# Warm-up products on TensorE, an earlier second weight piece, and another order of the start in a hybrid decoder layer on 8 cores

**Trace summary.** The page is one execution under the profiler, slowest core; times in us unless marked ns, Lnnn a source line. Parts: engine busy times, 40 slices in busy tenths (PEclk is TensorE's granted clock), DMA queues, the critical chain, the costliest instruction groups (busy, mean ns, idle before and its releaser), DMA issues.

```text
span 349.9 us, 4082 instructions; the slowest of 8 cores (343.4 to 349.9 us)
## 1 busy us (share of the span) xinstructions
PE 324.0 (93%) x1424; PEld 205.4 (59%) x1424; DVE 273.1 (78%) x412; ACT 220.1 (63%) x321; POOL 61.3 (18%) x90
## 2 busy tenths in 40 slices
PE   0799899999999999799997999999899999999994
PEld 0225489989899855255664555555455555555562
DVE  1362962998989886989829998995788989899961
ACT  2452922814723699684468555654599999999851
POOL 0000248912985000700000320100000000000010
PEclk9969989998999999899999999999999999999999
DMA  7999990702301569995999889799999999999701
GB/s 190 275 337 330 251 332 26 254 0 81 163 0 37 206 208 273 299 361 202 296 308 337 311 273 317 259 336 267 317 320 328 342 340 340 342 335 341 273 1 33
DMA packets 15252, 86.10 MB, mean 246 GB/s; under 512 B 2572, under 2 KB 3940, under 8 KB 5689
## 3 DMA queue, kind: packets, MB, share of 16 engines
q1 hardware_dynamic: 13652, 82.41, 71.4%
q10 hardware_dynamic: 1579, 3.43, 3.3%
HBM read 84.22 MB, written 1.61 MB: 245 GB/s over the span
## 4 chain that ended last, share of the span: by engine, by line
PE 56%; DVE 15%; ACT 14%; issue 8%; DMA 4%; SPq 1%; ACTq 0%; DVEq 0%
PE ps L998 26%; PE ps L1024 10%; ACT w_hi_part L516 7%; PE ps L980 7%; DVE w_lo L319 7%; DMA work<-in_x_pre 4%; PE ps L1058 2%; DVE more_lo L319 2%; PE ps L1132 2%; PE ps L1020 2%; PE ps L1038 1%; SPq L360 1%; DVE cscr L1405 1%; DVE work L1578 1%; ACT tok L814 1%
## 5 line engine op out<-in xcount | busy, mean ns | idle before, releaser
L319 DVE TENSOR_TENSOR w_lo<-w_raw,w_hi_part 128x1536 fp32r<-128x1536 f32 (+1 forms) x59 | 119.8, 2045 | 18.7 <-ACT w_hi_part L516 18.6
L516 ACT ACTIVATE w_hi_part<-w_raw 128x1536 fp32r<-128x1536 f32 (+1 forms) x59 | 98.8, 1688 | 19.9 <-PE ps L998 12.9
L998 PE MATMUL ps<-w_hi_part,br 128*70 128x512 f32 x234 | 67.6, 427 | 0.0
L998 PE MATMUL ps<-w_hi_part,xs_main 128*70 128x512 f32 (+1 forms) x172 | 54.7, 458 | 0.0
L998 PEld LDWEIGHTS ps<-w_hi_part,br 128*70 128x70 f32 x234 | 32.0, 140 | 27.1 <-issue 10.7
L1024 PE MATMUL ps<-xs_pre,w_hi_part 128*128 128x390 f32 x160 | 41.8, 342 | 0.6 <-DVE work L1394 0.6
L980 PE MATMUL ps<-w_raw,xs_f 128*128 128x512 f32 (+1 forms) x64 | 34.1, 651 | 8.0 <-DVE xs_f L1289 8.0
L998 PEld LDWEIGHTS ps<-w_hi_part,xs_main 128*70 128x70 f32 (+1 forms) x172 | 28.4, 169 | 20.4 <-issue 10.1
L319 DVE TENSOR_TENSOR more_lo<-more_raw,w_hi_part 128x1536 fp32r<-128x1536 f32 (+1 forms) x12 | 23.6, 1977 | 10.6 <-ACT w_hi_part L516 10.5
L1024 PEld LDWEIGHTS ps<-xs_pre,w_hi_part 128*128 128x128 f32 x160 | 29.3, 189 | 1.2 <-DVE work L1394 1.0
L1024 PE MATMUL ps<-xs_pre,w_lo 128*128 128x390 f32 x80 | 27.2, 340 | 0.0
(11 more groups left out here) (243 smaller groups left out, 447.9 us busy)
## 6 DMA issues: line engine op xcount, KB each, us to landing
w_raw<-in_weights SPq DMA_DIRECT2D x62, 1024.0 KB, 13.3
more_raw<-in_weights SPq DMA_DIRECT2D x12, 1024.0 KB, 11.6
work<-in_x_pre SPq DMA_DIRECT2D x1, 1560.0 KB, 13.1
w_raw<-in_weights SPq DMA_DIRECT2D x4, 256.0 KB, 6.3
gates<-in_b_gate ACTq DMA_DIRECT2D x1, 840.0 KB
rows<-in_rows SPq DMA_DIRECT2D x1, 536.0 KB, 28.4
h_pre<-in_x_main SPq DMA_DIRECT2D x1, 512.0 KB, 5.8
b_tok<-in_state_ssm ACTq DMA_DIRECT2D x1, 512.0 KB, 10.7
```

The lines of the kernel that those rows point to most:

```text
L319: e.tensor_tensor(w_part(u, 1)[:, cols], raw(u)[:, cols], w_part(u, 0)[:, cols].bitcast(F32), ALU.subtract).then_inc(w_lo_done, 1)
L516: act.activation(w_part(u, 0)[:, cols], raw(u)[:, cols], ACT.Copy).then_inc(w_hi, 1)
L998: mm = pe.matmul(acc[ACC[name]][0:lhs.shape[-1]], lhs, w_part(u, wp)[:, j * BANK:(j + 1) * BANK], start=(k == 0 and (wp, xp) == PASSES[0] ...
```

**Timings so far.**

| what | value |
|---|---|
| time before, median of 2 runs | 351.58 us (351.33 to 351.83) |
| the profiled execution's own time | 351.71 us |
| span of its slowest core (core 6) | 349.9 us, mean granted clock 0.973 |
| spans of the 8 cores | 343.4 to 349.9 us |
| busy share | PE 93%, PEld 59%, DVE 78%, ACT 63%, POOL 18% |
| chain that ended last, by engine | PE 56%, DVE 15%, ACT 14%, issue 8%, DMA 4% |
| DMA | 86.10 MB, mean 246 GB/s |

**Computes.**

```python
def layer(x, hist_a, h_ssm, hist_ssm, hist_ffn, lp):
    ...
    h = rmsnorm(x, norm1_g)
    proj = h @ w_in
    ...
    a1, a2, z, xbc, dt_raw, u, v = jnp.split(proj, [o1, o2, o3, o4, o5, o6], axis=-1)
    ga = a1 * jax.nn.sigmoid(a2)
    ca, new_hist_a = causal_dwconv(hist_a, ga, conf_conv_w, conf_conv_b)
    y_a = jax.nn.silu(layernorm(ca, conf_ln_g, conf_ln_b)) @ conf_w_out
    xbc_c, new_hist_ssm = causal_dwconv(hist_ssm, xbc, ssm_conv_w, ssm_conv_b)
    ...
    dt = jax.nn.softplus(dt_raw.astype(f32) + ssm_dt_bias.astype(f32))
    ...
    x = x + mixed @ w_o
    h2 = rmsnorm(x, norm2_g)
    up = h2 @ ffn_w_up
    ...
    x = x + (jax.nn.silu(agc) * av) @ ffn_w_down
```

**Modification.**

- Twelve products of a zeroed tile (280 columns, plain fp32) are issued on TensorE before unit 0. They wait only for two fills on GpSimd.
- The matrix of ones is filled on GpSimd and is no longer part of the loaded constants; the constants are now waited for by `turn_ga`, after unit 4.
- The loads are issued in another order: dt weights and unit 1 (in two parts) ahead of the prefix tokens, which come in two halves; then unit 2, the constants, and the rest.
- On TensorE the dt projection follows unit 1 where it followed unit 0, with the main tokens first; the prefix sum stands in the middle of unit 2 where it stood after unit 1.
- ACT squares the prefix tokens by halves, and makes both halves of their high parts before the prefix root; the split of unit 4 moves one step ahead. On DVE the main sum comes ahead of the dt gain, the gated product `glu` one step earlier, and the second half of the prefix low parts two steps later.

```diff
...
 UPB = 2
+WARM = 12
...
 N_ROW = _n
-CONST_BLOCKS = [("ident", P), ("ones", P), ("later", ST), ("incl", R), ("strict", R), ("ws_mask", 2 * R),
+CONST_BLOCKS = [("ident", P), ("later", ST), ("incl", R), ("strict", R), ("ws_mask", 2 * R),
                 ("group", 2), ("valid", STILES + 1), ("bs", 4)]
...
 HI_LAST = [SPLIT_UNITS[HI_COUNT[u] - 1 - HI] if SPLIT_BLOCKS[u] and HI_COUNT[u] > HI else None for u in range(UNITS)]
-STARTING = {-2: -1, -1: 0, 0: 1, 1: 3, 2: 3, 3: 5, 4: 7}
+STARTING = {-2: -1, -1: 0, 0: 1, 1: 3, 2: 4, 3: 5, 4: 7}
...
         eps = sb("eps", [P, 1])
+        ones = sb("ones", [P, P])
         tap_product = sb("tap_product", [P, 2, LINE_A - CKW + 1])
...
             return consts[0:rows_, CONST_AT[name]]
-        ident, ones = const("ident"), const("ones")
+        ident = const("ident")
...
-            e.wait_ge(w_landed[RAW_SLOT[u]], 16 * (RAW_USE[u] + (RAW_SLOT[u] != RAW_SLOT[0])))
+            e.wait_ge(w_landed[RAW_SLOT[u]], 16 * (RAW_USE[u] + (RAW_SLOT[u] not in RAW_SLOT[0:2])))
...
-            def first_unit():
-                for j in range(UB):
-                    cols = slice(j * BANK, (j + 1) * BANK)
-                    load(raw(0)[:, cols], ins["weights"][0][:, cols], f"first_landed{j}")
+            def unit_in_parts(u, blocks):
+                for j in range(0, UB, blocks):
+                    cols = slice(j * BANK, (j + blocks) * BANK)
+                    load(raw(u)[:, cols], ins["weights"][u][:, cols], f"first_landed{u * UB + j}")
...
             load(params[:, :], ins["params"], "params_landed")
-            load(x_in, ins["x_main"], "x_main_landed")
-            first_unit()
+            load(x_in, ins["x_main"], "params_landed")
+            unit_in_parts(0, 1)
+            load(w_dt[:, :, :], ins["w_dt"], "w_dt_landed")
+            unit_in_parts(1, 2)
+            for h in range(2):
+                ks = slice(4 * h, 4 * h + 4)
+                load(work[:, ks, 0:PRE], ins["x_pre"][:, ks], f"x_pre_landed{h}")
+            unit(2)
             load(consts[:, :], ins["consts"], "consts_landed")
-            load(w_dt[:, :, :], ins["w_dt"], "w_dt_landed")
-            load(work[:, :, 0:PRE], ins["x_pre"], "x_pre_landed")
-            unit(1)
-            unit(2)
-            unit(3)
-            for u in range(4, RAW):
+            for u in range(3, RAW):
                 unit(u)
...
             def clear():
+                pool.memset(ones[:, :], 1.0).then_inc(sem("c_masked"), 1)
                 pool.memset(eps[:, :], EPS).then_inc(sem("cleared"), 1)
...
                 pool.wait_ge(sem("silu_x"), 4)
-                pool.wait_ge(sem("c_masked"), 1)
+                pool.wait_ge(sem("c_masked"), 2)
                 pool.tensor_copy(c_masked[:, 0, :, 0:NP_], xs70[:, 10:12, 0:NP_]).then_inc(sem("c_masked"), 1)
...
             def squares_prefix():
-                act.wait_ge(sem("x_pre_landed"), 16)
-                act.activation(sq_pre, work[:, :, 0:PRE], ACT.Square).then_inc(sem("sq"), 1)
+                for h in range(2):
+                    ks = slice(4 * h, 4 * h + 4)
+                    act.wait_ge(sem(f"x_pre_landed{h}"), 16)
+                    act.activation(sq_pre[:, ks], work[:, ks, 0:PRE], ACT.Square).then_inc(sem("sq"), 1)
...
                 -2: [copy_table, x_main], -1: [squares_main, root_main, squares_prefix],
-                1: [lambda: x_prefix(0), root_prefix, lambda: x_prefix(1), sigmoid_a], 5: [lines_a, raw_x(0)], 6: [dt_exp, store_a, store_line_a, lambda: store_x(0)],
+                1: [lambda: x_prefix(0), lambda: x_prefix(1), root_prefix, sigmoid_a], 5: [lines_a, raw_x(0)], 6: [dt_exp, store_a, store_line_a, lambda: store_x(0)],
                 7: [lines_x(0), raw_x(1), convs(0, 4)], 8: [decays, lambda: store_x(1)], 9: [lines_x(1), raw_x(2), convs(4, 8)],
...
                 first_split = UB - SPLIT_BLOCKS[u]
-                if first_split and u:
+                if first_split and u >= 2:
                     wait_landed(pe, u)
...
                 for j, (name, k) in blocks[0:first_split]:
-                    if u == 0:
-                        pe.wait_ge(sem(f"first_landed{j}"), 16)
+                    if u == 0 or u == 1 and j % 2 == 0:
+                        pe.wait_ge(sem(f"first_landed{u * UB + j}"), 16)
                     if j == UB // 2 and u in amid:
...
+            def warm_up():
+
+                pe.wait_ge(sem("c_masked"), 2)
+                zeros = c_masked[:, :, :, :].rearrange("p a g n -> p (a g n)")
+                for _ in range(WARM):
+                    pe.matmul(tr[1][0:P, 0:zeros.shape[-1]], zeros[:, 0:P], zeros, start=True, stop=True)
+
             def sum_main():
-                pe.wait_ge(sem("consts_landed"), 16)
                 pe.wait_ge(sem("ssq"), 1)
                 own = ssq[:, PRE:]
-                pe.matmul(st[1][:, 0:P], ones, own, start=True, stop=True)
+                pe.matmul(st[1][:, 0:P], ones[:, :], own, start=True, stop=True)
                 pe.matmul(tr[0][:, 0:1], own, ones[:, 0:1], start=True, stop=True).then_inc(sem("sums"), 1)
...
                 pe.wait_ge(sem("root"), 1)
-                pe.matmul(st[0][:, 0:PRE], ones, ssq[:, 0:PRE], start=True, stop=True)
+                pe.matmul(st[0][:, 0:PRE], ones[:, :], ssq[:, 0:PRE], start=True, stop=True)
                 pe.matmul(tr[0][:, 1:2], ssq[:, VPRE:PRE], ones[:, 0:1], start=True, stop=True).then_inc(sem("sums"), 1)
...
                 pe.wait_ge(sem("w_dt"), 1)
-                pe.wait_ge(sem("x_pre_landed"), 16)
                 for k in range(KD):
-                    pe.matmul(pre[0][0:HEADS, 0:PRE], w_dt[:, k], work[:, k, 0:PRE], start=(k == 0), stop=(k == KD - 1))
+                    pe.matmul(pre[1][0:HEADS, 0:P], w_dt[:, k], x_in[:, k], start=(k == 0), stop=(k == KD - 1))
                 for k in range(KD):
-                    mm = pe.matmul(pre[1][0:HEADS, 0:P], w_dt[:, k], x_in[:, k], start=(k == 0), stop=(k == KD - 1))
+                    if k % 4 == 0:
+                        pe.wait_ge(sem(f"x_pre_landed{k // 4}"), 16)
+                    mm = pe.matmul(pre[0][0:HEADS, 0:PRE], w_dt[:, k], work[:, k, 0:PRE], start=(k == 0), stop=(k == KD - 1))
                 mm.then_inc(sem("dt_raw"), 1)
...
             def turn_ga():
+                pe.wait_ge(sem("consts_landed"), 16)
                 wait_freed(pe, "a1")
...
                 mm.then_inc(sem("y_diag"), 1)
-                pe.wait_ge(sem("c_masked"), 3)
+                pe.wait_ge(sem("c_masked"), 4)
                 pe.wait_ge(sem("h0_landed"), 16)
...
             plan = {
-                0: [sum_main, project_dt], 1: [sum_prefix], 4: [turn_ga], 5: [turn_dt], 6: [turn_x(0)], 7: [cumulate],
+                -1: [warm_up], 0: [sum_main], 1: [project_dt], 4: [turn_ga], 5: [turn_dt], 6: [turn_x(0)], 7: [cumulate],
                 8: [turn_x(1)], 9: [turn_b], 10: [turn_x(2)], 12: [state_steps((0, 1), ())],
...
             }
-            amid = {END["wo1"]: lambda: turn_x2(0)}
+            amid = {2: sum_prefix, END["wo1"]: lambda: turn_x2(0)}
             plan.setdefault(END["wo1"] + 1, []).append(lambda: turn_x2(1))
...
             def gained_main():
-                dve.wait_ge(sem("params_landed"), 16)
-                dve.wait_ge(sem("x_main_landed"), 16)
+                dve.wait_ge(sem("params_landed"), 32)
+                dve.wait_ge(sem("params_landed"), 32)
                 for k in (0, 4):
...
             plan = {
-                -2: [gained_main, gain_dt], -1: [lambda: sum_blocks(sq_main, ssq[:, PRE:], "sq", 1, "ssq"), x_lo_main, rstd_main],
-                1: [lambda: sum_blocks(sq_pre, ssq[:, 0:PRE], "sq", 2, "ssq"), lambda: x_lo_prefix(0), rstd_prefix, dt_rows,
-                    lambda: x_lo_prefix(1)],
-                3: [glu], 5: [lambda: [prefix_lines(pi) for pi in (0, 1)], dt_input], 6: [softplus],
+                -2: [gained_main], -1: [lambda: sum_blocks(sq_main, ssq[:, PRE:], "sq", 1, "ssq"), gain_dt, x_lo_main, rstd_main],
+                1: [lambda: sum_blocks(sq_pre, ssq[:, 0:PRE], "sq", 3, "ssq"), lambda: x_lo_prefix(0), rstd_prefix, dt_rows],
+                2: [glu], 3: [lambda: x_lo_prefix(1)], 5: [lambda: [prefix_lines(pi) for pi in (0, 1)], dt_input], 6: [softplus],
                 7: [prefix_and_convs((2, 3, 4, 5), (0, 1, 2, 3), 5)], 9: [coefficients, prefix_and_convs((6, 7, 8, 9), (4, 5, 6, 7), 5)],
...
         blocks = {
-            "ident": np.eye(P), "ones": np.ones((P, P)), "later": i[:, None] > np.arange(ST)[None, :],
+            "ident": np.eye(P), "later": i[:, None] > np.arange(ST)[None, :],
             "incl": same70 & (row70[:, None] <= row70[None, :]), "strict": same70 & (row70[:, None] > row70[None, :]),
...
             "bs": np.ascontiguousarray(b_s[:, own_tok % CH].T)}
...
```

**Forecast.** The prediction took TensorE, where the change acts, to be short of data and of clock speed. Savings of 3.2 + 3.1 + 2.5 = 8.8 us, less about one for a just-in-time unit, gave 343.8 us, range 340.5 to 348.5.

**Effect.** Run time went down by 1.6%.

The changed kernel takes 0.9844 of the time of the kernel before (95% interval 0.9818 to 0.987): 351.6 us become 346.1 us by that ratio, 5.5 us less. That is faster, by 1.6%; the forecast had been 7.8 us and most likely over 2%.

What follows compares the result with a forecast made beforehand.

Steps and rivals of the forecast that it cites:

- the product of unit 1 fills TensorE's wait: Start of TensorE: unit 1, loaded ahead of the prefix tokens, is multiplied during the 3.25 us idle; 3.2 us off the path.
- the later landing of the tokens is covered: Prefix tokens land some 2 to 3 us later; unit 1's product and the main tokens' dt product cover that.
- the twelve products of zeros last about 11 us: Warm-up ahead of unit 0: about 11 us at low clock, so unit 0's possible saving of about 3 us counts nothing.
- the dt projection takes 5.2 us where it took 8.29: dt projection on TensorE: if the clock is up by then, about 5.2 us instead of 8.29, 3.1 us more saved.
- the earlier split and gated product save 2.5 us: Unit 3's end through unit 5: most of about 1.5 us chain loss and unit 5's slowness removed, 2.5 us.
- unit 5's slow products: TensorE at unit 5: high products take 3.33 us where unit 4 took 2.18; most of that loss should be saved.
- a unit that lands just in time: Deduction from the summed savings: about one us lost to a weight unit landing just in time.
- all later stages simply move ahead: From the first held product on, TensorE is busy without a break and DMA at 0.24 share, so the gain carries through.
- the way to the other side: DMA saturated to about 50 us, splits wait for unit 7, warm-up delays unit 0 by 3 us: gain absorbed, 353 us.
- the sum of 8.8 us: Whole forecast gain before the deduction of about one us: 3.2 + 3.1 + 2.5 us.

**Why the forecast had the direction right and the size wrong.**

The main cause of the measured gain: TensorE no longer idles behind the first weight unit while the prefix tokens land, because unit 1 is loaded ahead of them and multiplied in that time, and the steps of DVE and ACT around unit 4 are ordered so that the gated product is ready before unit 5. With the new loads alone (and the dt projection moved behind unit 1) the middle core took 345.2 beside 347.4 us, so 2.2 us less. The new order of the steps gave 3.0 us on top (342.2 us); with the old order put back into the whole change it took 344.6 us, 2.5 more. The warm-up products gave nothing that can be measured: without them the kernel took 0.9851 of the time before, with them 0.9844 (middle core 342.2 and 342.1 us).

The step that failed is the size of the terms: the forecast read them from the slowest core alone and summed them to 8.8 us. Below, "the first held product" is the first product with prefix tokens behind unit 5, from where on the forecast let all later stages move ahead. These are the averages over the eight cores of the two profiles:

| step | forecast, us | average of the cores, us |
|---|---|---|
| TensorE is ready for unit 4 sooner (wait filled, dt projection faster) | 3.2 + 3.1 | 4.7 (37.95 to 33.29) |
| losses removed between unit 4 and the first held product | 2.5 | 1.8 (1.68 of idling, 0.14 of slow products) |
| new waits, for unit 4 and ahead of the first held product | about -1 | -1.4 (0.59 and 0.84) |
| first held product sooner | 7.8 | 5.05 (46.63 to 41.58) |

- Said: the product of unit 1 fills TensorE's wait, and the later landing of the tokens is covered. Right: on the slowest core after, TensorE ran without a break from unit 1 at 14.51 us to the end of unit 3. The wait so removed was 3.25 us on the slowest core and 2.65 us on average; a new one for unit 1 of 0.65 us on average came in.
- Said: the twelve products of zeros last about 11 us, so nothing is counted for the faster unit 0. The products took 8.59 us on the slowest core and unit 0 3.60 us, but to count nothing was right.
- Said: if the clock is up, the dt projection takes 5.2 us where it took 8.29, so 3.1 us are gained. The product did take 5.40 us, but as a term of the sum this was mis-sized, because 8.29 us was the slowest core's row. It was worth 1.4 us on average (6.80 to 5.40 us). On core 1 of the same profile the kernel before already ran it at the high clock:

```profile
17.67 5.40 PE L1058 MATMUL ps<-work,w_dt 128*16 128x390 f32 x16 [1.49 <-DMA work<-in_x_pre]
```

  Three of the eight cores before showed the granted clock at its 1.2 GHz level through most of that product, two for about half as long, and three not at all. And what kept up the clock was not the warm-up: without those products the dt product took 5.40 us too, and with them but in the old place it took 8.37 us, after 4.35 us of idling. The Trainium skill, "TensorE: Matmul & The Clock Gate", in its section "HAM oscillation — how this bites in real kernels", names a wait for a load as what throttles TensorE again, and for the kernel it describes it advises doing the products that need no new load ahead of the wait. The traces here agree: through the dt product the granted clock was 1.00 on all eight cores where unit 1 filled the wait, and it was down to 0.50 on all eight where only the products of zeros stood ahead of it.
- Said: the earlier split and gated product save 2.5 us between unit 3 and unit 5, of which 1.1 us for unit 5's slow products. The idling was on all eight cores before, and it is gone on all eight after, because DVE makes the gated product ahead of the low part of unit 5. The slow products, the other 1.1 us, were on one core of eight, core 6, which I had read:

```profile
44.56 1.11 PE L1038 MATMUL ps<-consts,tok 128*128 128x128 f32 x4 [1.67 <-DVE tok L1340]
```

  The size came out about right all the same (2.5 to 3.0 us for the order), in part by luck. Once the loads are moved, the old order costs more than it did before: TensorE then idled 2.79 us for the gated product (core 2, with everything but the order changed) and, with the new loads alone, ran the high products of unit 5 slowly, 3.2 to 3.8 us for 2.10, on five of six cores. The forecast did not have this.
- Said: about one microsecond off for a unit that lands just in time. The kind was right and the size too small, 1.4 us on average and 2.6 us on the slowest core. The landing of unit 4 is now the bound on seven of eight cores: ACT waits 2.45 us and TensorE 1.93 us for it on the slowest, and with 0.75 MB more ahead of it the kernel took 3.1 us longer. The bytes ahead of unit 4 are the same as before but for a few, so what TensorE gains beyond that landing is lost in the wait. I had not asked when unit 4 can be there at all, although DMA was busy throughout. With 0.5 MB less ahead of it the kernel gained no more than 0.4 us on the middle core, so the chain on ACT stands close behind.
- Said: from the first held product on, all later stages simply move ahead. Right in the middle of the cores: the exponential of dt on ACT starts 4.5 us sooner (61.4 to 56.9 us) and the last ACT instruction 4.35 us sooner (343.3 to 338.9). Between the two slowest cores it was not: 7.0 us at the first held product, 4.9 us at the end (349.9 to 345.0). Some 1.5 us of that are lost at 181 us, where core 2 after, but not core 6 before, fell to the low clock once TensorE had idled 1.87 us for DVE; the seven other cores after idled as long there and kept the clock. The stretches of core 2 from 179 us on (busy us of PE, PEld, DVE, ACT, POOL, then granted clock, DMA share, GB/s):

```profile
179.00:181.00 2.00, 1.42 (x8) 0.76 (x9) 2.00 (x2) 1.98 (x3) 0.00 (x0) 1.00 0.89 315
181.00:185.00 4.00, 4.00 (x12) 2.13 (x10) 3.97 (x9) 2.92 (x7) 0.00 (x0) 0.57 1.03 381
```

- Said, as the way to the other side: the splits wait for unit 7, and the gain is absorbed. ACT does wait 6.67 us for unit 7, but TensorE is in the first held product all that time, which needs nothing of it.

So the sum of 8.8 us was one core's sum: there the first held product did start 7.0 us sooner. The forecast took every loss of the slowest core of one profile as removable, when part of them were low-clock stretches that fall on one core or another in each execution, and the changed kernel has such stretches of its own.

**What to carry to other kernels.**

When a kernel's time is that of its slowest core, read each loss on all cores before it goes into a sum: what all cores show can be removed, what one shows will partly come back on another. After every removed wait, ask which load the next step needs and how many bytes stand ahead of it; that landing time bounds the gain, whatever the savings add up to. When a start is made faster, look again at the order of the steps behind it: here the old order cost 1.7 us of idling before the loads were moved and up to 3.9 us after. Fill a wait with work that is needed later anyway; products of zeros ahead of an unfilled wait raised the pace here only until TensorE idled.

**What the runs showed of the hardware.**

- Warm-up products did not carry the clock over the wait that they made longer: with them alone in the kernel before, the granted clock was 0.50 from 20 to 25 us on core 7, after 4.35 us of idling.
- The granted clock of the profile did not show the slow start. It was 1.00 from 8 to 14 us on core 6 before, while the eight records of unit 0 took 6.60 us there, and 3.60 us behind the products of zeros (core 2 of the changed kernel, granted clock 1.00 as well).
- Waits at the same place of the program lowered the clock on some cores and not on others: those ahead of the dt product, 16 to 24 us, on five of eight cores before the change; and after it one of 1.84 us ahead of unit 1 (core 7, 0.50 from 16 to 18 us) and one of 1.87 us at 179 us (core 2), each on one core of eight.
- A load of 0.75 MB more cost 3.1 to 3.4 us, where 340 GB/s, the rate of the neighbouring stretches, would give 2.3 us (an estimate); the next unit's split started 3.0 us later, so the landing itself moved by more than that rate gives. Why is open. Leaving out 0.5 MB let the split start 0.6 us sooner only.
